# Two output pieces side by side, later row scaling, earlier sample steps and norm weights, and a last output in three pieces

**Trace summary.** One profiled execution on the slowest core, in us unless ns is written; L12 is line 12 of the kernel. 1 busy time (PEld: TensorE's weight loads), 2 busy tenths in 40 slices (PEclk: granted clock), 3 DMA queues, 4 the chain that ended last, 5 costly groups with the idle time before them and its releaser, 6 DMA issues.

```text
span 461.4 us, 7787 instructions; the slowest of 8 cores (457.8 to 461.4 us)
## 1 busy us (share of the span) xinstructions
PE 428.8 (93%) x2364; PEld 195.5 (42%) x2364; DVE 302.7 (66%) x647; ACT 176.8 (38%) x296; POOL 142.6 (31%) x241
## 2 busy tenths in 40 slices
PE   3679999999999989999999999999999999999990
PEld 1334445444444434444434444444444444444440
DVE  1654746667975587866487666776656654877665
ACT  3425243382025803348033750037302651334054
POOL 8345011610044642651037263082004310371000
PEclk9989999999999999999999999999999999999997
DMA  7999999970429632720546004000040004220013
GB/s 199 176 171 180 214 256 188 172 139 19 77 45 168 104 63 80 224 98 2 70 153 225 12 4 94 2 28 4 2 92 2 1 1 90 93 112 8 1 47 136
DMA packets 35833, 43.28 MB, mean 94 GB/s; under 512 B 27256, under 2 KB 27888, under 8 KB 34224
## 3 DMA queue, kind: packets, MB, share of 16 engines
q0 software_dynamic: 4288, 20.45, 23.6%
q1 hardware_dynamic: 5296, 14.88, 10.1%
q10 hardware_dynamic: 26208, 7.45, 8.3%
HBM read 42.19 MB, written 10.09 MB: 113 GB/s over the span
## 4 chain that ended last, share of the span: by engine, by line
PE 76%; DVE 8%; ACT 6%; issue 5%; DMA 2%; POOL 1%; ACTq 0%; DVEq 0%; POOLq 0%
PE pF L543 51%; PE pF L1069 20%; DMA xg<-x 2%; DVE mix L1024 2%; PE pF L1005 1%; PE pF L1042 1%; ACT vscr L832 1%; DVE xg L1075 1%; DVE hT L532 1%; DVE vn_sb L644 1%; ACT vscr L488 1%; DVE mix L1046 1%; DVE ss L632 1%; PE pF L573 1%; PE pT L510 1%
## 5 line engine op out<-in xcount | busy, mean ns | idle before, releaser
L543 PE MATMUL pF<-hT,win 128*128 128x512 bf16 x1024 | 232.8, 381 | 3.5 <-DVE vn_sb L644 2.5
L543 PEld LDWEIGHTS pF<-hT,win 128*128 128x128 bf16 x1024 | 99.1, 98 | 120.6 <-issue 7.8
L1069 PE MATMUL pF<-wout,mix 128*128 128x512 bf16 x512 | 114.5, 379 | 1.7 <-DVE mix L1024 1.6
L1069 PEld LDWEIGHTS pF<-wout,mix 128*128 128x128 bf16 x512 | 48.8, 98 | 62.4 <-issue 5.9
L1075 DVE TENSOR_TENSOR xg<-pF,xg 128x512 f32<-128x512 f32 x64 | 44.1, 690 | 32.6 <-PE pF L1069 31.3
L543 PE MATMUL pF<-win,hT 128*128 128x512 bf16 x256 | 57.2, 379 | 2.6 <-DVE hT L532 1.6
L500 ACT ACTIVATE hb<-xg,ssx 128x1024 bf16<-128x1024 f32 x28 | 32.0, 1145 | 71.6 <-PE pF L1069 57.7
L488 ACT ACTIVATE vscr<-xg 128x1024 bf16<-128x1024 f32 x40 | 42.2, 1056 | 38.2 <-DVE xg L1075 26.4
L451 POOL TENSOR_SCALAR ssx<-ssx 128x1 f32<-128x1 f32 (+3 forms) x24 | 11.0, 457 | 139.9 <-ACT vscr L488 131.9
L629 ACT ACTIVATE vscr<-pF 128x512 f32<-128x512 f32 x32 | 19.1, 597 | 75.9 <-PE pF L543 56.3
L451 POOL TENSOR_SCALAR ss<-ss 128x4 f32<-128x4 f32 (+1 forms) x34 | 10.4, 307 | 103.0 <-DVE ss L632 102.4
(11 more groups left out here) (112 smaller groups left out, 334.2 us busy)
## 6 DMA issues: line engine op xcount, KB each, us to landing
win<-win_h POOLq DMA_DIRECT2D x8, 1024.0 KB, 44.1
y<-xg SPq DMA_DIRECT2D x12, 512.0 KB, 3.3
xg<-x SPq DMA_DIRECT2D x9, 512.0 KB, 5.5
wout<-wout_h POOLq DMA_DIRECT2D x4, 1024.0 KB, 32.6
xg<-x POOLq DMA_DIRECT2D x7, 512.0 KB, 46.5
win<-win_h POOLq DMA_DIRECT2D x4, 256.0 KB, 12.9
win<-win_h POOLq DMA_DIRECT2D x2, 512.0 KB, 19.7
y<-hT SPq DMA_DIRECT2D x4, 256.0 KB, 2.1
```

The source lines that it names most:

```text
L543: r = h.matmul(out=out_ap, lhsT=lhsT(k), rhs=rhs(k), start=(k == 0), stop=(k == 7))
L1069: r = h.matmul(out=pf[:, :], lhsT=mix[:, k, i * 128:(i + 1) * 128], rhs=wout[l][:, hf, k, :], start=(k == 0), stop=(k == 7))
```

**Starting point.**

| | before |
|---|---|
| time, median of 3 runs (lowest to highest) | 462.12 us (461.82 to 463.88) |
| time of the profiled execution | 462.98 us |
| its span on the slowest core (all cores 457.8 to 461.4) | 461.4 us |
| PE busy | 428.8 us, 93% |
| DVE busy | 302.7 us, 66% |
| ACT busy | 176.8 us, 38% |
| POOL busy | 142.6 us, 31% |
| chain that ended last | PE 76%, DVE 8%, ACT 6%, issue 5%, DMA 2% |

**Reference program.**

```python
def layer(x, past_pool, start_pos, norm_g, w_in, w_pool, pool_scale, v_norm_g, w_s, b_s, w_out):
    h = rmsnorm(x, norm_g)
    proj = jnp.einsum('btd,de->bte', h, w_in)          # a_in | a_gate | u | v | b_gate, 512 each
    ...
    # group A: trailing means over 2/4/8/16 positions minus the token, a 128x128 map per group, a scale
    a_out = pool_mix(ctx, past_pool.shape[1], start_pos, w_pool, pool_scale) * jax.nn.silu(a_gate)
    # group B: per head and chunk of 128 positions, u * (tril(W_s) @ rmsnorm(v) + b)
    vn = rmsnorm(v.reshape(B, T, N_HEADS_B, HEAD_DIM_B), v_norm_g.reshape(N_HEADS_B, HEAD_DIM_B))
    b_out = chunk_mix(u.reshape(B, T, N_HEADS_B, HEAD_DIM_B), vn, w_s, b_s).reshape(B, T, W_B)
    b_out = b_out * jax.nn.silu(b_gate)
    y = x + jnp.einsum('bte,ed->btd', jnp.concatenate([a_out, b_out], axis=-1), w_out)
    ...
```

**Modification.** The first two pieces of the output stage run their first half of the contraction side by side before their second halves (`out_two`), in every item but the last. The scaling of the next rows on ScalarE comes behind all four b_gate activations and no longer between them. Of the sample hooks, the statistics and the scaling of v and the transposition of `ds` come earlier, and the transposition of the mixed sample rows one output tile later. The norm weights are multiplied into `hT` ahead of the final-norm work of the same output tile. In the last item the last output tile is done in columns 0-511, 512-767 and 768-1023 instead of two halves; `times_g` and the store are rewritten for it, the store still in two halves.

```diff
@@ -809,7 +809,8 @@
             def __init__(self, G):
                 super().__init__(G)
                 self.c1 = ctr["c"]
-                ctr["c"] += TPG
+                self.c2 = self.c1 + TPG
+                ctr["c"] += TPG + 1
 
             def store(self, i, load_next=None):
 
@@ -826,49 +827,61 @@
                     if self.G * TPG + j + NSLOT < NT:
                         load_tile(self.G * TPG + j + NSLOT)
 
-            def square_half(self, i, hf):
-                xa = xap(self.G, i)[:, hf * 512:(hf + 1) * 512]
-                c = self.c0 + i if hf else self.c1 + i
-                S.emit(ACT, lambda h: h.activation(out=junk[:, 0:512], in_=xa, func=AF.Square, scale=RD,
-                                                   accum_out=ssx[:, c:c + 1]),
-                       reads=[xbuf(self.G, i), buf("ssx")], writes=[buf(f"ssx_{c}"), buf("vscr")])
-
-            def mean_half(self, i):
-                c = self.c1 + i
-                S.emit(DVE, lambda h: h.tensor_scalar(out=rsx[:, c:c + 1], in0=ssx[:, c:c + 1], scalar1=EPS,
+            def square_part(self, i, p, c):
+                xa = xap(self.G, i)[:, c]
+                a = self.cols(i)[p]
+                S.emit(ACT, lambda h: h.activation(out=junk[:, 0:c.stop - c.start], in_=xa, func=AF.Square, scale=RD,
+                                                   accum_out=ssx[:, a:a + 1]),
+                       reads=[xbuf(self.G, i), buf("ssx")], writes=[buf(f"ssx_{a}"), buf("vscr")])
+
+            def cols(self, i):
+                return (self.c0 + i, self.c1 + i, self.c2)
+
+            def mean_part(self, i, p):
+
+                cs = self.cols(i)
+                a = cs[p]
+                if p:
+                    S.emit(DVE, lambda h, b=cs[0]: h.scalar_tensor_tensor(
+                        out=rsx[:, a:a + 1], in0=ssx[:, a:a + 1], scalar=ssx[:, b:b + 1], in1=epsb[:, 0:1], op0=ALU.add,
+                        op1=ALU.add), reads=[buf(f"ssx_{a}"), buf(f"ssx_{cs[0]}"), buf("epsb")], writes=[buf(f"rsx_{a}")])
+                    return
+                S.emit(DVE, lambda h: h.tensor_scalar(out=rsx[:, a:a + 1], in0=ssx[:, a:a + 1], scalar1=EPS,
                                                       scalar2=None, op0=ALU.add),
-                       reads=[buf(f"ssx_{c}")], writes=[buf(f"rsx_{c}")])
-
-            def rstd_halves(self, i):
-                c, c1 = self.c0 + i, self.c1 + i
+                       reads=[buf(f"ssx_{a}")], writes=[buf(f"rsx_{a}")])
+
+            def rstd_parts(self, i, last):
+                c, c1 = self.cols(i)[last], self.cols(i)[last - 1]
+                self.cr = c
                 S.emit(ACT, lambda h: h.activation(out=rsx[:, c:c + 1], in_=ssx[:, c:c + 1], func=AF.Sqrt,
                                                    bias=rsx[:, c1:c1 + 1]),
                        reads=[buf(f"ssx_{c}"), buf(f"rsx_{c1}")], writes=[buf(f"rsx_{c}")])
                 S.emit(DVE, lambda h: h.reciprocal(out=rsx[:, c:c + 1], in_=rsx[:, c:c + 1]),
                        reads=[buf(f"rsx_{c}")], writes=[buf(f"rsx_{c}")])
...
@@ -887,14 +900,14 @@
                 hk["o1"] = [lambda: s_tr(l)]
             if n in (2, 4):
                 l = n // 2 - 1
-                hk["ag"] = [lambda: s_proj(l), lambda: s_a(l), lambda: s_gate(l, 0), lambda: s_gate(l, 1)]
-                hk["bg"] = [lambda: s_u(l), lambda: s_v(l)]
-                hk["h1"] = [lambda: s_v2(l)]
-                hk["h2"] = [lambda: s_u2(l), s_tr_ds]
+                hk["ag"] = [lambda: s_proj(l), lambda: s_v(l), lambda: s_a(l), lambda: s_gate(l, 0), lambda: s_gate(l, 1)]
+                hk["bg"] = [lambda: s_u(l), lambda: s_v2(l)]
+                hk["h1"] = [s_tr_ds]
+                hk["h2"] = [lambda: s_u2(l)]
                 if l == 0:
                     hk["v"] = [lambda: load_wout(1, deps=stage_ops)]
                 hk["h3"] = [lambda: s_pool(l)]
-                hk["o0"] = [lambda: s_mix(l)]
+                hk["o1"] = [lambda: s_mix(l)]
                 hk["o2"] = [lambda: s_out(l)]
             if n == 5:
                 hk["v"] = [s_final]
@@ -1016,8 +1029,9 @@
                        reads=[pfb], writes=[buf(f"mix{4 + hh}")])
                 if hh:
                     pool_mm(hh - 1)
-                    if nrm is not None and n > 0:
-                        nrm.scale(hh - 1)
+            if nrm is not None and n > 0:
+                for i in range(NHB):
+                    nrm.scale(i)
             at("bg")
             def u_mm(hh):
                 pf, pfb = proj_fm(l, C_U + hh * 128)
@@ -1060,21 +1074,46 @@
             at("h0")
             at("h3")
 
+            def out_part(i, c, hk, bank):
+
+                pf, pfb = bank
+                w = c.stop - c.start
+                hf, c0 = c.start // 512, c.start % 512
+
+                def f(h):
+                    r = None
+                    for k in range(4 * hk, 4 * hk + 4):
+                        r = h.matmul(out=pf[:, 0:w], lhsT=mix[:, k, i * 128:(i + 1) * 128],
+                                     rhs=wout[l][:, hf, k, c0:c0 + w], start=(k == 0), stop=(k == 7))
+                    return r
+                S.emit(PE, f, reads=[buf(f"mix{k}") for k in range(4 * hk, 4 * hk + 4)] + [buf(f"wout{l}_{hf}")],
+                       writes=[pfb])
+
+            def out_add(i, c, bank):
+                pf, pfb = bank
+                xa = xap(G, i)[:, c]
+                S.emit(DVE, lambda h: h.tensor_tensor(out=xa, in0=pf[:, 0:c.stop - c.start], in1=xa, op=ALU.add),
+                       reads=[pfb, xbuf(G, i)], writes=[xbuf(G, i)])
+
+            def out_cols(i, c):
+                bank = bankF.alloc()
+                out_part(i, c, 0, bank)
+                out_part(i, c, 1, bank)
+                out_add(i, c, bank)
+
+            HF = (slice(0, 512), slice(512, 1024))
+
             def out_mm(i, hf):
-                pf, pfb = bankF.alloc()
+                out_cols(i, HF[hf])
+
+            def out_two(a, b):
+
+                banks = [bankF.alloc() for _ in range(2)]
                 for hk in range(2):
-                    def f(h, hk=hk):
-                        r = None
-                        for k in range(4 * hk, 4 * hk + 4):
-                            r = h.matmul(out=pf[:, :], lhsT=mix[:, k, i * 128:(i + 1) * 128],
-                                         rhs=wout[l][:, hf, k, :], start=(k == 0), stop=(k == 7))
-                        return r
-                    S.emit(PE, f, reads=[buf(f"mix{k}") for k in range(4 * hk, 4 * hk + 4)] + [buf(f"wout{l}_{hf}")],
-                           writes=[pfb])
-                xa = xap(G, i)
-                S.emit(DVE, lambda h: h.tensor_tensor(
-                    out=xa[:, hf * 512:(hf + 1) * 512], in0=pf[:, :], in1=xa[:, hf * 512:(hf + 1) * 512], op=ALU.add),
-                    reads=[pfb, xbuf(G, i)], writes=[xbuf(G, i)])
+                    for (i, hf), bank in zip((a, b), banks):
+                        out_part(i, HF[hf], hk, bank)
+                        if hk:
+                            out_add(i, HF[hf], bank)
 
             if n == 0:
                 nrm.square(0)
@@ -1082,8 +1121,9 @@
                 nrm.rstd(0, 2)
                 nrm.scale(0)
                 nrm.scale(1)
-                for i in range(TPG):
-                    out_mm(i, 0)
+                out_two((0, 0), (1, 0))
+                out_mm(2, 0)
+                out_mm(3, 0)
                 nrm.square(2)
                 nrm.rstd(2, 1)
                 nrm.scale(2)
@@ -1105,28 +1145,33 @@
                 nrm.scale(3)
                 norm_dt(3)
             for i in range(TPG):
-                out_mm(i, 0)
-                if nx is None:
-                    fin.square_half(i, 0)
-                    fin.times_g(i, 0)
-                    fin.mean_half(i)
-                out_mm(i, 1)
-                if nx is None:
-                    fin.square_half(i, 1)
-                    fin.times_g(i, 1)
-                    fin.rstd_halves(i)
-                    fin.store_halves(i)
+                if nx is None and i == TPG - 1:
+                    pieces = (HF[0], slice(512, 768), slice(768, 1024))
+                else:
+                    pieces = HF
+                if i == 0 and nx is not None:
+                    out_two((0, 0), (0, 1))
+                elif nx is not None:
+                    out_mm(i, 0)
+                    out_mm(i, 1)
+                else:
+                    for p, c in enumerate(pieces):
+                        out_cols(i, c)
+                        fin.square_part(i, p, c)
+                        fin.times_g(i, c)
+                        if p + 2 == len(pieces):
+                            fin.mean_part(i, p)
+                    fin.rstd_parts(i, len(pieces) - 1)
+                    fin.store_parts(i, pieces)
                     continue
                 at(f"o{i}")
+                if i in (1, 2):
+                    norm_g(nx[1], i - 1, 2 * i - 1)
```

(26 more changed lines are left out.)

**After the run.** The kernel now needs 1.5% less time.

The changed kernel takes 455.69 us (median of 4 runs, 455.08 to 456.34) against 462.44 us (median of 4, 461.82 to 463.88) for the kernel before it: a ratio of 0.9846, 95% interval 0.9824 to 0.9868, so 6.75 us or 1.5% less.

The account below looks back on a forecast made before the run. TensorE was taken to bound the kernel until the last output stage: 462.1 - 5.7 (waits) + 0.6 (tail) = 457.0 us, then 458.4 us with about three quarters of the waits' gain counted; range 455.9 to 461.6 us, 8 times in 10.

Parts of the forecast that it names:

- a quarter off the waits: At the next joins: some removed waits return as smaller ones, about three quarters of the gain counted, giving 458.4 us.
- priced the output stages at their recorded waits: Output stage: seven waits for the last u product, 1.6 us together, covered by four more matmuls of a second piece.
- put nothing down for the scaling: Scaling of the next rows behind the b_gate activations: the prediction's sum has no term for this move.
- TensorE bounds the kernel up to the last output stage: First item to last output stage: only TensorE's idle time at the places touched can be won; losses lie in the tail.
- The four waits that were named: TensorE's waits: last u product 1.6 us, norm weights 1.6, sample's transposed input 1.5, bank behind sample statistics 1.0.
- The sum of 5.7 us: TensorE's four attacked waits added together, 5.7 us to be gained before the tail's loss and any returning waits.
- The norm weights came out at 1.94 us for 1.6 us: Next item's projection: its 1.6 us wait goes when the 1.28 us final-norm multiply moves behind the norm weights.
- The sample items: Items with sample work: pooling product's wait for transposed input, 1.5 us, and u product's wait for a bank, 1.0 us.
- the strongest case against itself: Earlier sample transposition waits for GpSimd's sum about as long as before, other waits move on, tail longer: 463.0 us.
- The sample steps were priced by themselves: Sample transposition one head earlier and statistics ahead of the b_gate stage: waits of 1.5 and 1.0 us counted as gains.
- The tail grows by 0.6 us: Last output tile, a VectorE and ScalarE chain: three pieces add links, only last add and square halve; 0.6 us more.
- One link was miscounted: Last output tile: three pieces were said to add one more add, product, square and mean, within the 0.6 us.

**Why the prediction was right in direction and too small.**

The prediction was 458.4 us, the measured time 455.69 us. Three steps made the forecast too small: it took a quarter off the waits for some that would come back (1.4 us), it priced the output stages at their recorded waits (1.1 us), and it put nothing down for the scaling (1.1 us).

The main cause of the gain: the reorderings took away idle time of TensorE at joins where it waited for work of VectorE or ScalarE. Most of that work stood in a queue behind less urgent work; at the start of an output stage it was the last u product itself, and the second piece's first half now fills the wait. TensorE's busy time stayed at 428.9 us, and its stretches from the first item's output stage to the last item's became 8.4 us shorter together. Undone one by one, the two output pieces side by side were worth 2.8 us of the stretch from the second item to the last output stage, the norm weights ahead of the final norm 3.1 us, and the scaling behind the gates with the earlier sample steps, as a pair, 3.4 us. These three sum to 9.4 us, more than the 8.05 us saved there, because the parts meet: output stages that start sooner and are shorter make late norm weights dearer (3.1 us when undone, 1.94 us in the stretches of the change) and a single first piece too (0.35 us more in each of the two items with sample work). The pieces in the last output tile took 0.75 us back.

- **TensorE bounds the kernel up to the last output stage, and its waits are what can be won.** Right. The four waits that were named (for the last u product, for the norm weights, for the sample's transposed input, for the bank behind the sample's statistics) fell from 5.7 us to 0.2 us in the profile.
- **The sum of 5.7 us took recorded waits for lost time.** This step failed for the output stages: 1.6 us forecast, 2.68 us measured. A start with one piece lost 0.31 us from matmul start to matmul start (1.17 us for four that take 0.86 us unbroken, with the output pieces one after the other again), of which 0.15 us is in the wait's record. The Trainium skill, in "TensorE: Matmul & The Clock Gate", section "Step-by-step: what each phase is for", says that in a stream the drain of one matmul overlaps the fill of the next; the trace agrees in that the loss at a break is larger than the recorded gap, but it models the ends, so it gives no size for the drain by itself. The norm weights came out at 1.94 us for 1.6 us. The sample items came near by luck, 2.69 us for 2.5 us: at the third item's 1.6 us each they would have saved 3.2 us, and a new wait of 0.5 us in the fifth took the difference.
- **Nothing was set down for the scaling behind the gates.** This step failed too, by 1.07 us. The wait stood in the profile (the bias product in the item of group 1, layer 1, 1.0 us), but under the name of VectorE's u product, which the change does not move. With the scaling alone put between the gates again the wait came back at 0.94 us, and the timeline shows why: ScalarE stood 0.72 us in front of the first scaling, for GpSimd's reciprocal root, with two gates behind it whose banks the bias product needs, and the product started 0.25 us behind the last of them.
- **A quarter of the waits would come back at the next join.** Wrong, and with 1.4 us the largest single part of the miss; no row stood behind the quarter. What came back is one wait of 0.5 us, the sample's transposition waiting for GpSimd's sum. As the strongest case against itself the prediction had named that transposition, with the other waits moving on too and 463.0 us; in the third item the sum came in time, in the fifth it was 0.5 us late on six of the eight cores, which shows in the stretch from the bias product to the first output matmul, 7.61 us there against 7.12 us in the third.
- **The sample steps were priced by themselves, without the scaling.** They do not act by themselves. With the sample steps alone put back the kernel took 463.92 us, as long as before the change (463.05 us beside it), because the sample's squares then wait on ScalarE behind three scalings (3.22 us), and the eviction of the last pooling product waits behind them on VectorE. With both put back it took 458.69 us. The moves are one change.
- **The tail grows by 0.6 us.** Right in kind: 0.78 us, and with two halves in place of three pieces the stage ended in 25.05 us instead of 25.80 us. TensorE had finished long before (at 442.8 of 454.3 us), so shorter pieces only added links to a chain of VectorE and ScalarE; an add of half the columns took 0.42 us instead of 0.69 us. One link was miscounted: the three pieces have no second mean, but a single one of 0.22 us behind the second square, where two pieces have one of 0.15 us behind the first.

The terms as measured, 8.38 - 0.78 = 7.6 us, stand against a forecast of 5.1 us before the discount and 3.7 us after it: 1.4 us of the 3.9 us between are the discount, 1.1 us the output stages, 1.1 us the scaling, and 0.3 us the rest. The device time, with the scatter of the first item in it (58.0 to 60.1 us over the cores), fell by 6.75 us.

**What to carry to other kernels.**

Where one engine is over 90% busy, go through its waits by the bank or tile that each needs in the program, not by the name that the profile gives: a wait for several semaphores is put down to the last event, and the 1.0 us that the prediction left out was ScalarE's under VectorE's name. Price a gap from matmul start to matmul start: at a short break the recorded wait was half of what the gap cost (0.15 us of 0.31 us). Where queues run in order, work that is moved back also delays whatever stands behind its new place: look for the next user of that queue, as here the sample's 16 rows, left behind the moved scalings, cost 7.75 us.

**What was unexpected of the hardware.**

The first item takes longer on some cores than on others, and TensorE's clock goes with it. In the run of the changed kernel it took 58.4 us on core 2 from its first projection to the next item's, and 59.5 us on core 3; over the cores 58.0 to 60.1 us. The three cores at 59.5 to 60.1 us had a mean granted clock of 0.83 or 0.89 in one of two stretches, 20 to 30 or 30 to 46 us; the five at 58.0 to 58.4 us had 1.00 in both. Stretches of core 2 (us, busy time by engine and instructions, then the granted clock as a share, DMA share and GB/s):

```profile
20.00:30.00 10.00, 7.50 (x35) 3.07 (x33) 5.38 (x15) 2.39 (x4) 3.40 (x6) 1.00 1.03 174
30.00:46.00 16.00, 15.98 (x75) 7.28 (x76) 10.60 (x28) 6.89 (x11) 8.67 (x17) 1.00 1.03 180
```

and the same of core 3:

```profile
20.00:30.00 10.00, 7.50 (x34) 3.26 (x34) 5.13 (x13) 1.79 (x3) 2.54 (x4) 1.00 1.04 160
30.00:46.00 16.00, 15.04 (x63) 6.40 (x64) 9.45 (x28) 6.30 (x10) 9.53 (x19) 0.89 1.02 185
```

Both were at the upper level of 2.4 GHz and busy for 7.50 of 10 us before; then core 3 was granted 0.89 on the mean, so part of that stretch was spent at 1.2 GHz. These rows do not tell what makes the clock fall on one core and not on the other. Since the slowest of eight cores sets the time, this scatter of up to 2 us is as large as some of the parts tested here, and it is why they were judged by their stretches.
